# Eight PSUM banks in rotation and a batched FFN postnorm in a hybrid decoder layer

### What does this kernel compute?

```python
def conv_ffn(h, w_up, conv_w, w_down):
    u = causal_depthwise_conv(h @ w_up, conv_w)
    gate, val = jnp.split(u, 2, axis=-1)
    return (jax.nn.gelu(gate, approximate=True) * val) @ w_down

for l in range(DEPTH):
    u = rms_norm(h, norm_mix_pre[l]) * (1.0 + sc1) + sh1
    y = hybrid_mixer(u, ...)          # q, k of the DeltaNet are L2-normed after conv and silu
    h = h + g1 * rms_norm(y, norm_mix_post[l])
    u = rms_norm(h, norm_ffn_pre[l]) * (1.0 + sc2) + sh2
    y = conv_ffn(u, ffn_w_up[l], ffn_conv_w[l], ffn_w_down[l])
    h = h + g2 * rms_norm(y, norm_ffn_post[l])
```

### What was edited?

The rotation becomes eight banks wide outside the DeltaNet and attention stage, where it is set back to six. The down-projection takes the eight banks in fixed order instead of drawing six from the rotation. The mixer's postnorm of block `b` is written after the matmuls of block `b+1`. The FFN's postnorm takes the squares of all four blocks first, computes one rstd for the four, and then scales and adds block after block. In `conv_task` the `yield` between Ln and Exp goes.

```diff
         NROT = 6
         psA = [psums[6], psums[7]]
+        state["nrot"] = NROT
         def psum():
-            t = psums[state["ps"] % NROT]
+            t = psums[state["ps"] % state["nrot"]]
             state["ps"] += 1
             return t
@@
+        def postnorm_batch(xt, bankpairs, gw, ytr, jk):
+            ss2 = small.next()[:, 0:2 * NB]
+            for b in range(NB):
+                for hf in range(2):
+                    act(jk, bankpairs[b][hf][:, :], AF.Square, accum_out=ss2[:, 2 * b + hf:2 * b + hf + 1])
+            ss2v = ss2.rearrange("p (b h) -> p b h", h=2)
+            ss = small.next()[:, 0:NB]
+            tt("dve", ss, ss2v[:, :, 0], ss2v[:, :, 1], ALU.add)
+            r = rstd_from_ss(ss, NB, 1.0 / D)
+            for b in range(NB):
+                yt = ytr.next()
+                for hf in range(2):
+                    stt(yt[:, hf * 512:(hf + 1) * 512], bankpairs[b][hf][:, :], r[:, b:b + 1], gw[:, hf * 512:(hf + 1) * 512], ALU.mult, ALU.mult)
+                tt("pool", xt[:, b, :], xt[:, b, :], yt, ALU.add)
@@ at the start of a tile
+                state["nrot"] = 8
@@ conv_task
                         act(acc, ps2[:, :], AF.Ln, bias=L2_EPS)
-                        yield
                         act(acc, acc, AF.Exp, scale=-0.5, bias=(-0.5 * float(np.log(128.0)) if ui == 0 else 0.0))
@@ output projection
+                pend = None
                 for b in range(NB):
                     phs = [psum(), psum()]
                     for hf in range(2):
                         for kc in range(KC):
                             mm(phs[hf][:, :], mT[:, kc, b * 128:(b + 1) * 128], wo[hf][:, kc, :], start=(kc == 0), stop=(kc == KC - 1))
-                    postnorm_residual(xt, b, phs, g1w, ytmp_r)
+                    if pend is not None:
+                        postnorm_residual(xt, pend[0], pend[1], g1w, ytmp_r)
+                    pend = (b, phs)
+                postnorm_residual(xt, pend[0], pend[1], g1w, ytmp_r)
@@ down-projection
-                banks = [psum() for _ in range(NROT)] + psA
+                banks = list(psums)
@@
-                for b in range(NB):
-                    postnorm_residual(xt, b, [banks[b * 2], banks[b * 2 + 1]], g2w, ytmp2_r, jk=jk2)
+                postnorm_batch(xt, [[banks[b * 2], banks[b * 2 + 1]] for b in range(NB)], g2w, ytmp2_r, jk2)
```

### What did one profiled run look like?

How to read it: one execution, slowest core, us unless ns; L and a number is a source line. 1 busy time by engine, 2 the same in 40 slices (tenths; PEclk the granted TensorE clock), 3 DMA queues, 4 the chain that set the end, 5 groups by cost and what they waited for, 6 DMA issues and landing times.

```text
span 3690.8 us, 48830 instructions; the slowest of 8 cores (3651.0 to 3690.8 us)
## 1 busy us (share of the span) xinstructions
PE 2574.6 (70%) x13758; PEld 1320.3 (36%) x13758; DVE 1921.6 (52%) x3802; ACT 1871.7 (51%) x3626; POOL 1160.2 (31%) x956
## 2 busy tenths in 40 slices
PE   1656677667875669756886568756697567976686
PEld 0333323333432433333433334323343343333342
DVE  0554362554727547465555557365472654655463
ACT  0643352643836447455656447364483544654473
POOL 1124262123522325122431235222351322512343
PEclk7768788768987789867997689876898678985798
DMA  9524997302331123301323013220233012320132
GB/s 142 132 40 89 159 182 165 126 18 80 121 137 35 35 80 132 126 18 35 126 103 126 18 63 126 89 95 18 86 126 131 29 35 92 132 100 10 60 131 78
DMA packets 111723, 334.61 MB, mean 91 GB/s; under 512 B 16051, under 2 KB 66371, under 8 KB 83812
## 3 DMA queue, kind: packets, MB, share of 16 engines
q1 hardware_dynamic: 50276, 287.43, 21.8%
q0 software_dynamic: 61184, 44.06, 9.5%
HBM read 327.26 MB, written 48.27 MB: 102 GB/s over the span
## 4 chain that ended last, share of the span: by engine, by line
PE 34%; DVE 26%; ACT 17%; issue 11%; DMA 8%; POOL 2%; DVEq 1%; ACTq 0%; SPq 0%; POOLq 0%
PE ps L141 34%; DVE arena L141 26%; ACT arena L141 15%; DMA arena<-wsc_dq 2%; ACT L141 2%; POOL arena L141 1%; DMA out<-arena 1%; DMA arena<-w_dn 1%; DVEq L203 1%; DMA arena<-w_up 1%; DMA arena<-ada_w 1%; DMA arena<-w_o 1%; DMA arena<-w_in 1%; ACTq L203 0%; DMA arena<-cT 0%
## 5 line engine op out<-in xcount | busy, mean ns | idle before, releaser
L141 PE MATMUL ps<-arena 128*128 128x512 bf16 (+7 forms) x13758 | 2574.6, 350 | 1090.2 <-DVE arena L141 539.5
L141 PEld LDWEIGHTS ps<-arena 128*128 128x128 bf16 (+4 forms) x13758 | 1320.3, 117 | 2344.0 <-issue 1553.0
L141 POOL TENSOR_TENSOR arena<-arena 128x512 bf16<-128x512 f32 (+3 forms) x864 | 1099.0, 1291 | 2340.3 <-DVE arena L141 1173.7
L141 ACT ACTIVATE arena<-ps 128x512 bf16<-128x512 f32 (+5 forms) x1304 | 559.4, 437 | 1023.3 <-PE ps L141 866.6
L141 DVE SCALAR_TENSOR_TENSOR arena<-ps,arena 128x510 f32<-128x510 f32 (+4 forms) x1072 | 742.6, 698 | 227.1 <-ACT arena L141 177.4
L141 ACT ACTIVATE arena<-arena 128x512 f32<-128x512 f32 (+6 forms) x1215 | 574.7, 507 | 431.6 <-DVE arena L141 351.9
L141 DVE TENSOR_TENSOR arena<-ps,arena 128x512 bf16<-128x512 f32 (+5 forms) x938 | 523.6, 597 | 468.6 <-PE ps L141 290.8
L141 ACT ACTIVATE arena<-ps,arena 128x512 f32<-128x512 f32 (+2 forms) x688 | 473.3, 690 | 164.7 <-PE ps L141 144.4
L141 ACT ACT_TABLE_LOAD x227 | 291.2, 1283 | 188.1 <-PE ps L141 91.6
L141 DVE TENSOR_TENSOR arena<-arena 128x512 bf16<-128x512 f32 (+5 forms) x236 | 161.7, 696 | 420.5 <-ACT arena L141 417.5
L141 DVE SCALAR_TENSOR_TENSOR arena<-arena 128x2 f32<-128x2 f32 (+4 forms) x852 | 301.2, 354 | 90.6 <-DVE arena L141 2.8
(11 more groups left out here) (13 smaller groups left out, 39.6 us busy)
## 6 DMA issues: line engine op xcount, KB each, us to landing
arena<-wsc_up SPq DMA_DIRECT2D x77, 1024.0 KB, 5.8
arena<-wsc_dn SPq DMA_DIRECT2D x35, 1024.0 KB, 5.4
arena<-x SPq DMA_DIRECT2D x8, 2048.0 KB, 9.0
out<-arena SPq DMA_DIRECT2D x8, 2048.0 KB, 7.6
arena<-wsc_ga SPq DMA_DIRECT2D x14, 1024.0 KB, 4.8
arena<-wsc_gd SPq DMA_DIRECT2D x14, 1024.0 KB, 6.4
arena<-wsc_wo SPq DMA_DIRECT2D x14, 1024.0 KB, 5.8
arena<-ada_w POOLq DMA_DIRECT2D x12, 1024.0 KB, 18.4
```

The source lines that it names most:

```text
L141: op.fn = lambda e, meth=meth, kw=kw: getattr(e, meth)(**kw)
```

### What were the times without the change?

| what | value |
| --- | --- |
| time, median of 2 runs | 3767.16 us (3682.48 and 3851.84) |
| the profiled execution | 3692.4 us, span of its slowest core 3690.8 us |
| TensorE matmul busy | 2574.6 us (70%) |
| VectorE busy | 1921.6 us (52%) |
| ScalarE busy | 1871.7 us (51%) |
| GpSimd busy | 1160.2 us (31%) |
| chain that ended last | PE 34%, DVE 26%, ACT 17%, issue 11%, DMA 8% |
| mean granted TensorE clock, cores | 0.803 to 0.811 |

### Did it help?

The edit hardly moved the run time (-0.38%).

The kernel after takes 3679.79 us, the median of 40 runs, against 3692.38 us for the kernel before (39 runs); the ratio of the undisturbed runs is 0.9962, 95% interval 0.9946 to 0.9977, so about 14 us less (0.38% of 3692). The profiled execution took 3677.3 us, its span is 3674.8 us on the slowest core. In some executions a die runs at a lower granted clock; ratios, stage times and die spans leave these out. A die span is the mean span of the four cores of one die, and its median over a kernel's executions is finer than the ratio, which goes by the slowest core alone: 3659.7 us after, 3668.0 to 3670.8 us before in the three series of runs.

The account below looks back on a forecast made before the run. The tile-end chain, finishing with GpSimd's adds, takes back the batch's saving, and late weights hide transpose delay. Eight tiles at -2 to +1 us on 3682.48 to 3692.4 us; likeliest 3690 us, range 3645 to 3770.

Parts of the forecast that it names:

- -16 to +8 us: Whole kernel: eight tiles at -2 to +1 us each, on the undisturbed 3682.48 to 3692.4 us.
- the batched chain: FFN postnorm at tile end: squares 6.7, rstd 1.6, first scaling 1.4, adds 9.4; 19.1 us against 18.8 before.
- weights stuck behind the output store and the next input load: Before the convolution stage: VectorE idles 7.97 us waiting for weights, so the transposes' delay should vanish there.
- The late transposes: Tile boundary: most tiles wait for the last scaling, then transpose in series, some 3 to 5 us later.
- strongest way to a slower kernel: Seven boundaries: late transposes not absorbed, TensorE at lower clock through the next projection, 10 us each, giving 3765 us.
- The yield and the wider banks: Convolution stage: yield only reorders ScalarE; up-projection: two more banks let TensorE lead but end nothing earlier.
- VectorE's sum in the convolution stage: Convolution stage: VectorE works almost without a gap from 1538.95 to 1586.6; removing the yield leaves its sum unchanged.
- The shifted small buffers: Small-buffer ring: its parity shifts, which may spare about 2 us in half of the tiles.

### Why was the prediction right, and where its sizes were off?

**The outcome.** The forecast was no change to 2%, likeliest 3690 us; measured were 3679.79 against 3692.38 us, a ratio of 0.9962 (0.9946 to 0.9977). The main cause of an outcome so near to none: the largest edit, the batched FFN postnorm, puts a chain of the same length in place of the old one, 18.85 us against 18.83 from its first square to its last add, and that last add decides when the next tile's convolutions start. The small gain has two sources that the runs show. The batch alone gave 0.9966 (0.9944 to 0.9988), and nothing (0.9995, and 3668.0 us against 3668.0 as the mean span of a die's four cores) once the later users of the small buffers were put back on their old slots: what it brings, it brings through the shifted slots and not through its own chain. And in the whole change the convolution stages are 6.1 us shorter in sum, which they are not with the batch alone. The removed yield alone gave 1.0001, the eight banks alone 1.0004. The reordered mixer postnorm is the same program on every engine. The total lies inside the forecast of -16 to +8 us, but in part by terms that the forecast did not have, so its closeness is partly luck.

**Why the batch brings so little: right.** The prediction set the batched chain (eight squares, one rstd, the first scaling, four adds in series on GpSimd) at 19.1 us against 18.8 before. The trace shows 18.85 against 18.83, and on average the last add ends 17.74 us after the last down-projection matmul against 17.96. Before, each add ran while the next block was squared; batched, the first add has to wait for all squares (9.6 us after the first square instead of about 4.3) and the four adds take 9.27 us in a row. The Trainium skill, GPSIMD Engine Reference, section 3.1, gives 4497 ns for an f32 add of 2048 columns on GpSimd; the trace agrees within 4% for half the columns, at 2.32 us for 1024 (9.27 / 4).

**Why the end of the last add decides: right in effect, and shown.** The prediction held that weights stuck behind the output store and the next input load hide what the transposes lose. From the last add to the next tile's first convolution there are on average 22.59 us before, 22.26 after, and 22.51 us in a kernel whose last add comes 4.8 us sooner: that chain (store, landing, input load issued, weights issued behind it, weights landing) moves with the last add. Where no input load is left to issue, at the last tile boundary, it is 16.9 us in place of 22.9 to 24.2.

**The late transposes: right in kind, too large in size.** A delay of 3 to 5 us in most tiles was forecast, to be absorbed. It was 1.5 us on average and up to 3.6. With the banks drawn in the order of the rotation the transposed input came 2.3 us sooner, the next convolution started at the same point on average (40.24 against 40.00 us after the last matmul), and the ratio to the kernel before was 0.9956 (0.9928 to 0.9983), within its interval the same as with the delay. At the last boundary, where no late weights hide it, the delay cost 1.3 us. The forecast's strongest way to a slower kernel, late transposes that are not absorbed, did not come about; by its own numbers it would have given 3690 + 70 = 3760 us, not 3765.

**The yield and the wider banks: nearly right.** Both were put at nothing, and the ratio of neither alone shows a change. But the prediction's statement that VectorE's sum in the convolution stage stays as it is did not hold: with the yield alone the stage became 0.5 us shorter, in the whole change 0.8 us, 6.1 us over the eight tiles. VectorE was idle in it for 6.6 us after and 6.5 us before, and busy for 39.9 us in place of 40.8, so the same instructions took less time; why is open. ScalarE loads 211 tables in place of 227. In the up-projection VectorE is busy 8.86 of 10 us as before (8.85).

**The shifted small buffers: mis-sized.** The prediction gave about 2 us in half of the tiles. The wait does fall by 2.4 us on VectorE in such tiles (4.6 us against 7.0 after the last mixer matmul), but the FFN's pre-norm behind it gives most back, since its first square then waits 1.94 us that it did not wait before: 0.4 to 0.9 us arrive at its end. Of the unwanted waits one is gone and another has come. Still the batch alone, with its shifted slots, gained 9.9 us by that mean span, and with the slots kept in step nothing (0.0 us, -1.5 to 3.1); in the whole change, keeping them in step cost only 3.1 us (-0.2 to 4.3). The stages do not account for all of the 9.9 us: with the batch alone about 2 us lie at the boundaries and 2 us in the mixer, and 4 us in the DeltaNet and attention stage, which was also 2 to 3 us shorter with the slots kept, so that part may be no more than the spread between executions. Why the gains of the parts do not add up to that of the whole is open.

**What the prediction missed.** It saw the false waits on shared pages only as a by-product for the mixer postnorm, and not in the FFN postnorm that it took apart row by row. There, squares of two blocks out of four wait 1.9 to 2.0 us for the scaling of the block before, only because their small result buffers share a tracked page. With one page per slot, and nine slots in place of twelve, the last add came 4.8 us sooner in every tile and the kernel ran at 0.9829 (0.9785 to 0.9874), more than four times the gain of the whole change. Adding the batch to that made it slower, 0.9918 (0.9889 to 0.9948). So the batch gives something only against waits that need not exist; what it takes away in waits it spends on a later first add.

### What carries over to other kernels?

Before batching a chain across blocks, look at what ends it: where a slower engine does one step per block, the first of these steps should come as early as it can, and batching the steps ahead of it only moves the idle time. A wait in a timeline whose releaser has no data for the waiter is to be traced to the tracking of buffers; small results that share a tracked page serialise engines, and giving each its own page took 1.7% off the time here. A change that only shifts a ring of such buffers can gain or lose by moving these waits about, so a gain should be tested with the ring kept in step. A reordering in the source that leaves each engine's own order as it was can be put at zero, if its dependencies are compared too.

### What was not expected of the hardware?

Nothing in the chip's own behaviour: the adds, the squares and the scalings took the same time in every kernel (2.3, 0.6 and 0.7 us). New was how firmly the boundary holds together: over five kernels the mean time from the last add to the next convolution stayed between 22.26 and 22.73 us, though the last add itself moved by 4.8 us.
